# Expert stage of a two-layer model: rows of x fetched by indirect DMA, results stored by place and fetched by token

### Which function is being tuned?

```python
def hierarchical_moe(h, w_group_router, b_group_router, w_expert_router, b_expert_router,
                     w_gate, w_up, w_down):
    ...
    expert_ids = g_top[:, None] * EXPERTS_PER_GROUP + top_i      # 2 of 16 experts per token
    weights = p_group * top_p
    combine = jnp.sum(jax.nn.one_hot(expert_ids, N_EXPERTS, dtype=jnp.float32) * weights[..., None], axis=1)
    hid = jax.nn.silu(jnp.einsum('td,edf->tef', t, w_gate)) * jnp.einsum('td,edf->tef', t, w_up)
    out = jnp.einsum('tef,efd->td', hid * combine[:, :, None].astype(hid.dtype), w_down)
    return out.reshape(b, s, d)

def reference(...):
    for l in range(DEPTH):
        h = rmsnorm(x, g_mix[l])
        x = x + hybrid_mixer(h, ...)
        h = rmsnorm(x, g_ffn[l])
        x = x + hierarchical_moe(h, ...)
    return rmsnorm(x, g_final)
```

### Which lines change?

Three things change in the expert stage. (1) Before it, x is stored to DRAM row by row (`x_rows`, 1 MB). For pairs 4 to 7 the 128 rows of a pair are fetched from there by an indirect DMA of GpSimd, and TensorE transposes them, in place of the gather by matmul. (2) The results of pairs 0 to 3 are copied by ScalarE and stored by place to DRAM (`y_rows`, four stores of 0.5 MB); once all are there and gate/up of pair 5 is done, four indirect DMAs fetch for each token its two rows, and VectorE adds them to x, in place of four scatters. A token whose expert isn't among them gets a row of zeros. (3) The numbers of the rows are worked out: `place_weights` places the token's number too (a third column), and VectorE works out in `find_rows` the row of each token's results.

```diff
+                for t in range(TILES):                                  # ScalarE, ahead of the stage
+                    act.dma_start(x_rows[t * P:(t + 1) * P, :], xt[:, t, :]).then_inc(rows_stored, 16)
...
+                    def store_y(p):                                     # ScalarE, pairs 0 to 3, for high_y
+                        if p >= 2:
+                            act.wait_ge(y_stored[p % 2], 16 * (r * BY_ROWS // 2 + p // 2))
+                        act.wait_ge(y_half_full, r * PAIRS + p + 1)
+                        act.activation(y_out[p % 2][:, 0:512], Y[:, 0:512], ACT.Copy).then_inc(y_staged, 1)
+                        act.wait_ge(d_used, r * PAIRS + p + 1)
+                        act.activation(y_out[p % 2][:, 512:1024], Y[:, 512:1024], ACT.Copy).then_inc(y_staged, 1)
+                        act.wait_ge(y_staged, 2 * (r * BY_ROWS + p + 1))
+                        act.dma_start(y_rows[p * P:(p + 1) * P, :], y_out[p % 2][:, :]).then_inc(y_stored[p % 2], 16)
...
+                pool.wait_ge(rows_stored, 32 + 16 * TILES * (layer + 1))    # GpSimd
+                pool.wait_ge(indices_ready, (1 + (BY_ROWS > 0)) * layer + 1)
+                if FETCHED == 4:
+                    pool.wait_ge(fill_full, layer * N_FILLS + FILL_INDEX["gather1_3"] + 1)
+                for q in range(FETCHED, PAIRS):
+                    if q >= FETCHED + 2:
+                        pool.wait_ge(fill_full, layer * N_FILLS + FILL_INDEX[f"rows{q - 2}_1"] + 1)
+                    pool.indirect_dma_start(by_place[q % 2][:, :], None, x_rows[:, :],
+                                            bass.IndirectOffsetOnAxis(ap=token_of[:, q:q + 1], axis=0)
+                                            ).then_inc(rows_landed[q % 2], 16)
+                if BY_ROWS:
+                    pool.wait_ge(indices_ready, 2 * layer + 2)
+                    for i in range(2):
+                        pool.wait_ge(y_stored[i], stores(layer, i))
+                    pool.wait_ge(b_used, layer * PAIRS + 6)
+                    for t in range(TILES):
+                        for k in range(2):
+                            pool.indirect_dma_start(back[2 * t + k][:, :], None, y_rows[:, :],
+                                                    bass.IndirectOffsetOnAxis(ap=row_of[:, k, t:t + 1], axis=0)
+                                                    ).then_inc(back_landed[t], 16)
...
+                    def turned_rows(q):                                 # VectorE
+                        for b in range(2):
+                            bank_ = filled(f"rows{q}_{b}")
+                            gain = param("g_ffn", layer)[:, 4 * b:4 * b + 4].unsqueeze(2).broadcast_to([P, 4, P])
+                            dve.tensor_tensor(xg[q // 2 % 2][:, 4 * b:4 * b + 4, q % 2 * P:(q % 2 + 1) * P],
+                                              bank_.rearrange("p (c s) -> p c s", c=4), gain,
+                                              ALU.mult).then_inc(fills_taken, 1)
...
                     for p in range(PAIRS):
+                        if p == PAIRS - 1 and 0 < BY_ROWS < PAIRS - 2:
+                            add_back()
+                        if p >= BY_ROWS + 2:
+                            scattered(p - 2)
+                        if FETCHED <= p + 1 < PAIRS:
+                            turned_rows(p + 1)
                         hidden(p)
-                        if p >= 2:
-                            scattered(p - 2)
-                        if p >= 1:
+                        if p >= 1 and p > BY_ROWS:
                             low_y(p - 1)
...
+                    def turn_rows(q):                                   # TensorE
+                        pe.wait_ge(rows_landed[q % 2], 16 * (r * (PAIRS - FETCHED) // 2 + (q - FETCHED) // 2 + 1))
+                        for b in range(2):
+                            bank_ = fill(f"rows{q}_{b}")
+                            for c in range(4):
+                                ins = pe.transpose(bank_[:, c * P:(c + 1) * P], by_place[q % 2][:, (4 * b + c) * P:
+                                                                                            (4 * b + c + 1) * P],
+                                                   const("ident"))
+                            ins.then_inc(fill_full, 1)
...
                             place_weights()
                         if p >= 1:
                             turn_hidden(p - 1)
-                        if p >= 2:
+                        if p >= BY_ROWS + 2:
                             scatter(p - 2)
+                        if FETCHED <= p + 1 < PAIRS:
+                            turn_rows(p + 1)
+                        if p >= 1 and p > BY_ROWS:
+                            turn_selection(p - 1)
                         if p >= 1:
-                            turn_selection(p - 1)
                             down(p - 1)
-                        if p < PAIRS - 2:
+                        if p < 2 < FETCHED:
                             for b in range(2):
-                                gather(p // 2 + 1, 2 * (p % 2) + b)
+                                gather(1, 2 * p + b)
```

More of the change, by code:

```diff
@@ L58 @@
 RING = 15
+BY_ROWS = 4
+FETCHED = 4
 EXTRA_PASSES = SEQ // CAP - 1
@@ L67 @@
 for _p in range(PAIRS):
-    FILLS += [f"scatter{_p - 2}_{i}" for i in range(4)] if _p >= 2 else []
-    FILLS += [f"gather{_p // 2 + 1}_{2 * (_p % 2) + b}" for b in range(2)] if _p < PAIRS - 2 else []
+    FILLS += [f"scatter{_p - 2}_{i}" for i in range(4)] if _p >= BY_ROWS + 2 else []
+    FILLS += [f"rows{_p + 1}_{_b}" for _b in range(2)] if FETCHED <= _p + 1 < PAIRS else []
+    FILLS += [f"gather1_{2 * _p + _b}" for _b in range(2)] if _p < 2 < FETCHED else []
 FILLS += [f"scatter{_p}_{i}" for _p in (PAIRS - 2, PAIRS - 1) for i in range(4)]
@@ L219, in build @@
     sq_dump, _ = place("sq_dump", [P, TILES, D_MODEL], F32, gates_at + 8192)
+    by_place = [place(f"rows{i}", [P, D_MODEL], F32, gates_at + i * 4096)[0] for i in range(2)]
+    back = [place(f"back{i}", [P, D_MODEL], F32, at)[0]
+            for i, at in enumerate((hn_at, hn_at + 4096, hTf_at, hTf_at + 4096))]
+    y_out = [place(f"y_out{i}", [P, D_MODEL], F32, gates_at + 8192 + i * 4096)[0] for i in range(2)]
+    x_again, _ = place("x_again", [P, TILES, D_MODEL], F32, hh_at)
     y_hi, _ = place("y_hi", [P, D_MODEL], F32R, gates_at + 8192)
@@ L234, in build @@
     hidT, _ = place("hidT", [P, 2, P])
-    tokw, _ = place("tokw", [P, TILES, EXPERTS, 2])
-    scomb, _ = place("scomb", [P, PAIRS, 2])
+    tokw, _ = place("tokw", [P, TILES, EXPERTS, 3])
+    scomb, _ = place("scomb", [P, PAIRS, 3])
+    token_of, _ = place("token_of", [P, PAIRS], U32)
+    row_of, _ = place("row_of", [P, 2, TILES], U32)
     slot_of, _ = place("slot_of", [P, TILES, EXPERTS])
@@ L359, in build @@
         quarters_full, quarters_ready = sem("quarters_full"), sem("quarters_ready")
+        rows_stored, indices_ready = sem("rows_stored"), sem("indices_ready")
+        rows_landed = [sem(f"rows_landed{i}") for i in range(2)]
+        y_staged, y_stored = sem("y_staged"), [sem(f"y_stored{i}") for i in range(2)]
+        back_landed, back_added = [sem(f"back_landed{t}") for t in range(TILES)], sem("back_added")
+        x_back = [sem(f"x_back{i}") for i in range(DEPTH)]
         out_ready, waits_carried = sem("out_ready"), sem("waits_carried")
@@ L395, in extra_passes, with scatters, stores @@
             return total, mine
+        def scatters(r, p):
+            return r * (PAIRS - BY_ROWS) + p - BY_ROWS
+        def stores(r, i):
+            return 16 * (r + 1) * len(range(i, BY_ROWS, 2))
         def fill_bank(name):
@@ L493, in _ @@
             squares(start=True)
+            act.wait_ge(filler_ready, 1)
+            zero_row = pT[0:4, 0:2, :].rearrange("p a b -> p (a b)")
+            act.dma_start(x_rows[SEQ:SEQ + 1, :].rearrange("a (b n) -> (a b) n", b=4), zero_row).then_inc(rows_stored, 16)
+            act.dma_start(y_rows[BY_ROWS * P:BY_ROWS * P + 1, :].rearrange("a (b n) -> (a b) n", b=4), zero_row
+                          ).then_inc(rows_stored, 16)
             act.dma_start(pos_i[:, :], positions.broadcast_to([P, SEQ])).then_inc(pos_landed, 16)
@@ L676, in turned @@
                         act.activation(hidT[:, :, :], HT, ACT.Copy).then_inc(hidT_ready, 1)
-                        act.wait_ge(selt_full, r * PAIRS + p + 1)
-                        act.activation(selT[:, :, :], SELT, ACT.Copy).then_inc(selT_ready, 1)
+                        if p >= BY_ROWS:
+                            act.wait_ge(selt_full, scatters(r, p) + 1)
+                            act.activation(selT[:, :, :], SELT, ACT.Copy).then_inc(selT_ready, 1)
                     def high_y(p):
+                        if 0 < BY_ROWS == p:
+                            act.wait_ge(y_stored[0], stores(r, 0))
                         act.wait_ge(y_half_full, r * PAIRS + p + 1)
@@ L698, in _ @@
                 with act.If(mine):
```

(99 more changed lines are left out.)

23 lines of the change are left out of this document (12 added, 11 removed).

### What does the profiler show before the change?

One profiled execution on the slowest core, in us unless ns is written; L12 is line 12 of the kernel. 1 busy time (PEld: TensorE's weight loads), 2 busy tenths in 40 slices (PEclk: granted clock), 3 DMA queues, 4 the chain that ended last, 5 costly groups with the idle time before them and its releaser, 6 DMA issues.

```text
span 774.2 us, 11846 instructions
## 1 busy us (share of the span) xinstructions
PE 744.0 (96%) x5056; PEld 570.2 (74%) x5056; DVE 411.8 (53%) x568; ACT 271.6 (35%) x371; POOL 155.1 (20%) x97
## 2 busy tenths in 40 slices
PE   8989999999999999999999999999999999999994
PEld 6987999999988554444489999989999874444432
DVE  5675556665475633343485745756555673343344
ACT  4555544545342011111256355454443320211112
POOL 2994695000020000000000448800002000000000
PEclk9999999999999999999999999999999999999997
DMA  8726575333389459998417367633437875799921
GB/s 330 281 99 200 176 260 186 110 124 149 124 365 362 168 220 403 403 403 337 176 56 259 139 198 237 211 136 115 159 109 312 318 294 218 287 383 392 407 106 55
DMA packets 28359, 179.40 MB, mean 232 GB/s; under 512 B 3792, under 2 KB 4368, under 8 KB 7696
## 3 DMA queue, kind: packets, MB, share of 16 engines
q1 hardware_dynamic: 24768, 173.03, 58.5%
q10 hardware_dynamic: 3536, 5.58, 2.3%
HBM read 174.07 MB, written 1.05 MB: 226 GB/s over the span
## 4 chain that ended last, share of the span: by engine, by line
PE 79%; DVE 10%; POOL 5%; ACT 3%; DMA 2%; issue 1%; DVEq 0%; POOLq 0%; SPq 0%; ACTq 0%
PE ps L1702 15%; PE ps L1309 14%; PE ps L1311 13%; PE ps L1310 13%; PE ps L1729 7%; PE ps L1674 4%; PE ps L1539 3%; DVE w_lo L829 2%; PE ps L1425 2%; POOL full_turns L757 2%; DVE xt L1215 2%; PE ps L1548 1%; DMA pos_i<-positions 1%; ACT w_hi L474 1%; POOL tables L758 1%; PE ps L1744 1%
## 5 line engine op out<-in xcount | busy, mean ns | idle before, releaser
L829 DVE TENSOR_TENSOR w_lo<-raw,w_hi 128x2048 fp32r<-128x2048 f32 x68 | 154.9, 2284 | 78.3 <-ACT w_hi L474 77.9
L1309 PE MATMUL ps<-hT_hi,w_lo 128*128 128x256 f32 x640 | 184.3, 288 | 0.0
L1310 PE MATMUL ps<-hT_lo,w_hi 128*128 128x256 f32 x640 | 180.9, 283 | 0.0
L1311 PE MATMUL ps<-hT_hi,w_hi 128*128 128x256 f32 x640 | 180.9, 283 | 0.0
L474 ACT ACTIVATE w_hi<-raw 128x2048 fp32r<-128x2048 f32 x68 | 121.0, 1785 | 167.0 <-PE ps L1311 153.5
L1309 PEld LDWEIGHTS ps<-hT_hi,w_lo 128*128 128x128 f32 x640 | 122.0, 191 | 3.5 <-issue 3.1
L1310 PEld LDWEIGHTS ps<-hT_lo,w_hi 128*128 128x128 f32 x640 | 122.1, 191 | 0.2
L1311 PEld LDWEIGHTS ps<-hT_hi,w_hi 128*128 128x128 f32 x640 | 122.1, 191 | 0.0
L1702 PE MATMUL ps<-ring,xg 128*64 128x512 f32 x512 | 113.3, 595 | 0.0
L1702 PEld LDWEIGHTS ps<-ring,xg 128*64 128x64 f32 x512 | 35.5, 137 | 67.0 <-issue 65.1
L725 POOL TENSOR_SCALAR stat<-stat 128x2 f32<-128x2 f32 x5 | 1.0, 191 | 340.9 <-ACT hn L486 284.4
(11 more groups left out here) (257 smaller groups left out, 1298.5 us busy)
## 6 DMA issues: line engine op xcount, KB each, us to landing
ring<-moe_weights SPq DMA_DIRECT2D x96, 1024.0 KB, 9.8
raw<-mix_weights SPq DMA_DIRECT2D x64, 1024.0 KB, 4.9
raw<-mix_weights SPq DMA_DIRECT2D x4, 384.0 KB, 4.8
cst<-constants ACTq DMA_DIRECT2D x1, 1082.0 KB, 6.1
xt<-x SPq DMA_DIRECT2D x2, 512.0 KB, 4.5
raw<-mix_weights SPq DMA_DIRECT2D x2, 512.0 KB, 11.1
out<-hn SPq DMA_DIRECT2D x2, 512.0 KB, 2.7
gfin<-g_final ACTq DMA_DIRECT2D x1, 512.0 KB, 8.5
```

Of the source, the lines that this page charges most:

```text
L829: dve.tensor_tensor(lo[:, 0:width], raw[:, u % RAW_SLOTS, 0:width], hi[:, 0:width].bitcast(F32), ALU.subtract).then_inc(split_lo, 1)
L1309: pe.matmul(out_, lhs[1], rhs[0], start=start, stop=False, **kw)
L1310: pe.matmul(out_, lhs[0], rhs[1], start=False, stop=False, **kw)
L1311: return pe.matmul(out_, lhs[0], rhs[0], start=False, stop=stop, **kw)
```

### How fast was the old version?

| | |
|---|---|
| time, median of three runs | 771.48 us |
| the profiled execution: time, span | 775.98 us, 774.2 us |
| TensorE matmul busy | 744.0 us (96% of the span) |
| VectorE, ScalarE, GpSimd busy | 411.8, 271.6, 155.1 us |
| HBM read, written | 174.07 MB, 1.05 MB |
| mean DMA rate | 232 GB/s |

### What did the forecast say?

The prediction took the weight stream to bound the expert stage, so that TensorE's saving becomes waiting and each layer gets about 1 us longer: 771.5 + 2 x 1 = about 774 us, range 758 to 788 us.

### What happened to the run time?

Change in run time: +1.2%.

The changed kernel takes 782.01 us (median of four runs, 780.02 to 785.23) against 774.14 us of the kernel before beside it (770.68 to 777.64): a ratio of 1.0115, with a 95% interval of 1.0075 to 1.0155. That is some 9 us slower by this ratio, and 8 us by the two medians. The forecast was 774 us, within 758 to 788 us. The profiled execution took 781.51 us, its span is 779.7 us.

What follows compares the result with a forecast made beforehand.

Steps and rivals of the forecast that it cites:

- TensorE's saving turns into waiting: Expert stage: TensorE's saved time becomes waiting for weights, and each layer gets about 1 us longer.
- The size of TensorE's saving: Expert stage: 26.6 us of gathers and scatters leave, 4.2 us of transposes come; TensorE alone some 22 us shorter per layer.
- The delay of the stream: Second layer's weight stream: 6.3 MB of added transfers take 14.8 us, so the last unit lands near 751 us.
- where the last gate/up stands against the end of the stream: Second layer: its last unit lands two units of 2.5 us before the stream's end; gate/up ends near 749.4, against 748.3 us.
- The way to the other side: Expert stage: row transfers and stores overlap with weight reads; some 10 us earlier per layer, about 752 us; faster by over 1%: 0.27.
- The two ways to a slower end: Expert stage: row-wise transfers move fewer bytes per microsecond, or waits cost TensorE clock; unsized; slower by over 1%: 0.30.

Runs made afterwards that it cites:

- the three row widths: The changed kernel with rows of 128, 512 and 1024 columns (1024 is the changed kernel itself): 758.12, 770.06 and 782.01 us.

### Why was the prediction right, and where its sum was off?

**The main cause.** In its later part the expert stage already used the DMA engines nearly in full, and the change put 6.3 MB of rows per layer on them, in the very stretch in which the last 30.4 MB of weights come. The weights of the last pairs came later, and the stage (from the first gate/up to the end of the last) grew from 108.4 to 113.0 us in each of the two layers, 9.2 us in all. With rows of an eighth of the width and every step kept, the kernel took 758.1 us in place of 782.0; with the same stores and fetches of 6.3 MB a layer added to the kernel before as mere traffic, and its work left as it was, that kernel went from 772.0 to 780.3 us.

**TensorE's saving turns into waiting: right.** The forecast had TensorE save time and then lose it again to late weights. From the third gate/up to the fourth, where nothing was late, it took 11.4 us, for 15.7 us before, and then it waited for weights for 13.7 us in the second layer. The Trainium skill says the same of the engines ("Trainium Kernel Development and Optimization", Key Constraints): DMAs from all the issuing engines run on the same 16 DMA engines and interleave. The trace agrees: with rows on two other queues the sum of all the traffic stayed at 397 to 429 GB/s (in slices of 5.35 us), much the same as the 413 to 427 GB/s of the weights alone in their full slices before, and a weight unit of 1 MB took 16.5 us to land for 9.8.

**The size of TensorE's saving: overstated, without effect.** The forecast took 22 us per layer from the groups' busy times. Those times overlap: sixteen gather matmuls of some 0.29 us each stand in the chain that ended last with 2.09 us (the row below, of the kernel before), not with 4.6. The half of the gathers that the forecast priced at 13.1 us is 64 of them, some 8.4 us by this row. The stage of 113.0 us, less 13.7 us of waits and 5.7 us lost at the half clock (4.97 + 6.62 us for two halves of 3.65, 8.48 us for 7.04), leaves 93.6 us against 108.4 us before, a saving of 15 us. The weights' stream hides the error.

```profile
662.74 2.09 PE ps L1674 x16
```

**The delay of the stream: nearly right.** The forecast took all twelve transfers as added to the weights at 424 GB/s, which puts the end of the stream 10.6 us later. Counted from the first gate/up, the stream ended at 100.3 us before (740.2 - 639.9) and at 112.3 us after (753.5 - 641.2), 12.0 us later. The engines moved 420 GB/s on average instead of 424; on 36.7 MB that makes 0.8 of the 1.4 us. The store of x ahead of the stage was forecast to cost nothing, and that fits: between the two stages the kernel before took 267.6 us and the kernel after 268.1.

**The step that failed: where the last gate/up stands against the end of the stream.** The last gate/up needs the third unit from the end. The forecast let the units land one by one, 2.5 us apart, so that the last gate/up would end 1.4 us before the stream does, and priced the change at 1 us per layer. It ended 0.7 us after it. With small matmuls in TensorE's waits, which kept its clock up, the last weights for gate/up were there at 749.5 us and the stream ended at 752.1 us, 2.6 us later, though two whole units (2.1 MB, 5 us of the engines' time) were still to complete. From 749.54 us on the engines moved no more than 1.11 MB in that kernel's stage, in 160 packets. So nearly half of the last two units had come in before the third from last was complete. It was the same wherever the last gate/up waited for its second half: 1.1 to 1.25 MB of weights were still to come with rows of an eighth of the width, with plain fetches and with the traffic alone. These 2.1 us and the 1.4 us above are the 3.5 us per layer between the 1.1 us of the forecast and the 4.6 us measured. Why the third unit from the end is complete so late stays open. The Trainium skill has rules that bear on it ("DMA: Bandwidth & Descriptors", Queues, rings and completion order): each DMA engine takes turns between the queues that have work, packet by packet, and completions needn't come in the order of issue. Of the 160 packets 159 were of the weights' own queue, so there were no turns to take in these last 2.6 us; whether the second rule is the reason, no run here shows.

**The way to the other side: did not happen.** Had rows and stores overlapped with the weight reads instead of adding to them, the kernel would have come to about 752 us by the forecast. (Its sum has the last weights for gate/up at 735 us; by its own steps, two units of 2.5 us ahead of an end at 736, they would be there at 731, which gives some 744 us.) With the traffic alone, four stores and eight loads a layer beside the weights, all the engines together moved 415 to 428 GB/s in every full slice, where the weights alone had 413 to 427, and the kernel took 8 us longer.

**The two ways to a slower end: one absent, one harmless.** The forecast named row-wise transfers that move fewer bytes per microsecond, and waits that cost TensorE its clock. Plain fetches in place of the row-wise ones gave 781.0 us, so rows by index aren't dearer. The half clock did appear, but with small matmuls in the waits the mean clock rose from 0.980 to 0.995 of full speed and the kernel took 780.4 us, not clearly different from 782.0: what TensorE gains, it waits.

The measured ratio, 1.0115, lies just over the bound of 1%, an outcome given 0.30, and its interval reaches below that bound. The time lies inside the range, which was wide: of the slowdown itself the forecast had about a quarter (1.1 of 4.6 us per layer).

### What carries over to other kernels?

Before work is moved from an engine to DMA, look at the DMA rate of that stretch, slice by slice, and at the lead that the transfers have over the work that needs them. The 6.3 MB take 15 us of the engines' time per layer. In the kernel before, with its work left as it was, they cost 3.2 us in the first and 4.8 us in the second layer. An estimate of the rest from its trace: 4.5 us went into the dips (30.4 MB took 76.2 us instead of 71.7), and some 7 us into the lead of the last weights (there near 737.5 us, if 1.15 MB are still to come at that point as in the other kernels, and needed at 744.8). Once dips and lead are used up, every added byte is paid at nearly the full price (between the three row widths 2.0 to 2.2 us per MB), however idle the issuing queues are. A saving on an engine that runs just ahead of a saturated stream is worth no more than the slack of the stream; here the same change with rows of an eighth of the bytes gained 2%. When the time of a late transfer is worked out, do not put the transfers that are in flight together one unit's time apart: here the third unit from the end was complete when 1.1 to 1.25 MB of the last 2.1 MB were still to come.

### What did the runs show of the hardware that was not expected?

- Row-wise addressing costs nothing visible: with eight indirect fetches of 128 rows of 4 KB per layer the kernel took as long as with eight plain ones (782.0 and 781.0 us, in 2304 packets either way).
- The engines' common rate hardly depends on the mix: 422 GB/s with weights alone (mean of the nine full slices before), 420 with stores and indirect fetches, 421 with stores and plain loads. The Trainium skill ("DMA: Bandwidth & Descriptors", Where 436 GB/s comes from) gives a ceiling of 435 GB/s for the ports into SBUF; the highest slice of 5.35 us in the traces shown here is 432 GB/s, which agrees.
- In a full stream a unit of 1 MB takes far longer from its issue to its landing than its bytes need: 9.8 us with weights alone and 16.5 us with the rows beside them, for 2.5 us at 421 GB/s.
- Waits of 2 to 3.5 us, close after each other, were followed by the half level of TensorE's clock (a window of 5 us at 0.50 of 2.4 GHz, that is 1.2 GHz, in the middle of the stage), and half a gate/up took 6.62 us for 3.65. Not each time: in the first layer waits of 1.94 and 3.46 us were followed by a half at full speed (3.65 us). In a stage bound by its weights this changed nothing.
